# Branch projection inside attention: double-width weights in two buffers from block 5, five tanh rows, and merge's first weights loaded early

### Which function is being tuned?

```python
mod = silu(c) @ w_ada + b_ada            # shift, scale and gate rows, 6 x 2048
h = rms_norm(x, g_norm1) * (1 + scale1) + shift1
p = h @ w_in                             # x_rnn, gate_rnn, q, k, v, gm_rnn, gm_sb
hr = rg_lru(causal_depthwise_conv(x_rnn))
y_rnn = (gelu(gate_rnn) * hr) @ w_proj_rnn     # "branch projection", 1024 -> 2048
o_sb = stick_breaking_attention(q, k, v)       # 8 heads of 128
y_sb = o_sb @ w_proj_sb
merged = sigmoid(gm_rnn) * y_rnn + sigmoid(gm_sb) * y_sb
x = x + gate1 * (merged @ w_out)
# then the gated MLP with w_up and w_down
```

### Which lines change?

The shares of the woven groups over the heads change: v1 goes into heads 0 to 2 (6, 5, 5), ada into heads 3 to 7 (6, 6, 6, 7, 7), proj into all (4, 4, 4, 8, 8, 8, 8, 20). Blocks 0 to 4 of the projection keep the single buffer. From block 5 the weights come 256 columns at a time into two buffers in the place of the first values, V[0], which heads 0 to 3 read; so they wait for unit 160 (`c_O`). From the same block five rows hold the tanh values instead of three. Merge's first 256 columns of w_proj_sb have a buffer of their own in the same place, loaded at the end of attention, and GpSimd's merge loads wait for less. Some semaphores of the two norm stages are shared, which changes no wait's meaning.

```diff
-    share_v1 = (8, 8, 0, 0, 0, 0, 0, 0)
-    share_ada = (0, 0, 5, 5, 5, 5, 6, 6)
-    share_proj = (0, 0, 9, 9, 9, 9, 9, 19)
+    share_v1 = (6, 5, 5, 0, 0, 0, 0, 0)
+    share_ada = (0, 0, 0, 6, 6, 6, 7, 7)
+    share_proj = (4, 4, 4, 8, 8, 8, 8, 20)
...
+        LATE = 5
+        wpj2 = [A.alloc([128, 8, 256], BF16, off=V0_OFF + i * 4096) for i in range(2)]
+        wp_first = A.alloc([128, 8, 256], BF16, off=V0_OFF + 8192)
+        r_tr2 = [A.alloc([128, 512], F32, off=V0_OFF + 12288 + i * 2048) for i in range(2)] + r_tr
...
+            def load_pj2(n):
+                oc = LATE + 2 * n
+                width = min(256, D - oc * 128)
+                if n < 2:
+                    e.wait_ge(c_O, 160)
+                else:
+                    e.wait_ge(c_m, no[("proj", oc - 3, 3)] + 1)
+                e.dma_start(out=wpj2[n % 2][:, :, 0:width], in_=kcp(t["w_proj_rnn"][:, oc * 128:oc * 128 + width])).then_inc(s_wpj2[n], 16)
...
                 if what[0] == "qk" and what[3] == 3 and what[1] < 7:
                     load_wqk(what[2], what[1] + 1)
-                elif what[0] == "proj" and what[2] == 3 and what[1] < 15:
+                    if what[1] == 4 and what[2] == 0:
+                        load_pj2(0)
+                        load_pj2(1)
+                elif what[0] == "proj" and what[2] == 3 and what[1] + 1 < LATE:
                     load_pj(what[1] + 1)
+                elif what[0] == "proj" and what[2] == 3 and what[1] >= LATE and (what[1] - LATE) % 2 == 1 and what[1] + 3 < 16:
+                    load_pj2((what[1] - LATE) // 2 + 2)
...
+            e.dma_start(out=wp_first, in_=kcp(t["w_proj_sb"][:, 0:256])).then_inc(s_wpf, 16)
             e.dma_start(out=wg[0], in_=kcp(t["w_in"][:, 7168:7168 + 256])).then_inc(s_wg[0], 16)
...
+                        if ch == 15:
+                            e.wait_ge(c_O, 160)
+                            for k in range(2):
+                                load_tr(4 * LATE + k)
...
-            c_over(e)
+            e.wait_ge(c_O, 320)
+            e.wait_ge(c_sum, n_sum[319])
+            e.wait_ge(c_mW, n_diag[319])
+            e.wait_ge(c_qs, 64)
             for n in range(16):
                 load(n)
```

More of the change, by code:

```diff
@@ L247, in build_nc @@
         a_silu = sem("a_silu"); a_rt = sem("a_rt"); a_const = sem("a_const"); a_SC = sem("a_SC"); a_rd = sem("a_rd")
-        a_sq = sem("a_sq"); a_ln = sem("a_ln"); a_rs = sem("a_rs"); a_xn = sem("a_xn")
-        a_tr = sem("a_tr"); a_raw = sem("a_raw"); a_ada = sem("a_ada"); a_adm = sem("a_adm"); a_adr = sem("a_adr")
+        n_sq = sem("n_sq"); n_ln = sem("n_ln"); n_rs = sem("n_rs"); a_xn = sem("a_xn")
+        n_tr = sem("n_tr"); n_raw = sem("n_raw"); a_ada = sem("a_ada"); a_adm = sem("a_adm"); a_adr = sem("a_adr")
         a_mod = sem("a_mod"); a_affA = sem("a_affA"); a_affV = sem("a_affV")
@@ L280, in pe_a @@
                     if tt >= 2:
-                        e.wait_ge(a_raw, tt - 1)
+                        e.wait_ge(n_raw, tt - 1)
                     for kc in range(NKC):
                         ins = e.transpose(out=pairb(2 + step % 2)[:, kc, :], in_=xnr[tt % 2][:, kc * 128:(kc + 1) * 128], identity=identb)
-                    ins.then_inc(a_tr, 1)
+                    ins.then_inc(n_tr, 1)
                 if step % 2 == 0 and step < 16:
@@ L304, in act_a @@
                     if step >= 2:
[L305 to L310, removed]
+                        e.wait_ge(n_tr, step - 1)
+                    e.activation(out=xnr[step % 2], in_=xring[k], func=AF.Square, accum_out=small[0][:, k:k + 1]).then_inc(n_sq, 1)
+                    e.wait_ge(n_sq, step + 1)
+                    e.activation(out=small[1][:, k:k + 1], in_=small[0][:, k:k + 1], func=AF.Ln, scale=1.0 / D, bias=EPS).then_inc(n_ln, 1)
+                    e.wait_ge(n_ln, step + 1)
+                    e.activation(out=small[2][:, k:k + 1], in_=small[1][:, k:k + 1], func=AF.Exp, scale=-0.5).then_inc(n_rs, 1)
                 if step > 0:
                     tt = step - 1
-                    e.wait_ge(a_tr, tt + 1)
-                    e.activation(out=hT[:, :, tt * 128:(tt + 1) * 128], in_=pairb(2 + step % 2), func=AF.Copy).then_inc(a_raw, 1)
+                    e.wait_ge(n_tr, tt + 1)
+                    e.activation(out=hT[:, :, tt * 128:(tt + 1) * 128], in_=pairb(2 + step % 2), func=AF.Copy).then_inc(n_raw, 1)
             e.wait_ge(a_mod, 3)
             for tb in range(4):
-                e.wait_ge(a_raw, 4 * tb + 4)
+                e.wait_ge(n_raw, 4 * tb + 4)
                 sl = slice(tb * 512, (tb + 1) * 512)
@@ L338, in dve_a @@
             for step in range(16):
-                e.wait_ge(a_rs, step + 1)
+                e.wait_ge(n_rs, step + 1)
                 e.tensor_scalar(out=xnr[step % 2], in0=xring[step % 4], scalar1=small[2][:, step % 4:step % 4 + 1], scalar2=None, op0=ALU.mult).then_inc(a_xn, 1)
@@ L427, in free @@
                     else:
-                        e.wait_ge(a_raw, 16)
+                        e.wait_ge(n_raw, 16)
                 def proj(n, j, h):
@@ L570, in build_nc @@
         s_big = sem("wbig_in"); s_wa = slots("wada_in", 2); s_brow = sem("brow_in"); s_wpj = sem("wpj_in"); s_row = sem("row_out")
-        s_tr = slots("tr_in", 3); s_t1 = slots("t1_out", 3); s_os = slots("os_out", 2)
+        s_wpj2 = slots("wpj2_in", 2); s_wpf = sem("wpf_in")
+        s_tr = slots("tr_in", 3); s_t1 = slots("t1_out", 3)
+        s_tr2 = Slots([(sem("tr_in3"), 0), (sem("tr_in4"), 0)] + s_tr.after(4 * LATE))
+        s_t12 = Slots([(sem("t1_out3"), 0), (sem("t1_out4"), 0)] + s_t1.after(4 * LATE))
+        s_os = slots("os_out", 2)
         c_v0 = sem("c_v0"); c_v0c = sem("c_v0c")
@@ L597, in build_nc, with tr_buffer @@
         end_of_chain = {ch: max(i for i in range(len(units)) if chain_no[i] == ch) for ch in range(32)}
+        def tr_buffer(k):
+            if k < 4 * LATE:
+                return r_tr[k % 3], s_tr[k], s_tr.landed(k), s_t1[k], s_t1.landed(k)
+            n = k - 4 * LATE
+            return r_tr2[n % 5], s_tr2[n], s_tr2.landed(n), s_t12[n], s_t12.landed(n)
         def ada_piece(a):
@@ L660, in filler @@
                     elif kind == "proj":
-                        e.wait_ge(s_wpj, 16 * (what[1] + 1))
-                        e.wait_ge(b_dve, B_DVE)
+                        n = (what[1] - LATE) // 2
+                        if what[1] < LATE:
+                            e.wait_ge(s_wpj, 16 * (what[1] + 1))
+                            e.wait_ge(b_dve, B_DVE)
+                        else:
+                            e.wait_ge(s_wpj2[n], s_wpj2.landed(n))
                     else:
@@ L670, in filler @@
                     elif kind == "proj":
-                        lhs, rhs = wpj[:, kc, :], gT[:, kc, what[2] * 512:(what[2] + 1) * 512]
+                        n, half = divmod(what[1] - LATE, 2)
+                        lhs = wpj[:, kc, :] if what[1] < LATE else wpj2[n % 2][:, kc, half * 128:half * 128 + 128]
+                        rhs = gT[:, kc, what[2] * 512:(what[2] + 1) * 512]
                     else:
@@ L793, in group @@
                     k = 4 * what[1] + what[2]
-                    e.wait_ge(s_tr[k], s_tr.landed(k))
-                    e.scalar_tensor_tensor(out=r_tr[k % 3], in0=r_tr[k % 3], scalar=1.0, in1=src, op0=ALU.add, op1=ALU.mult).then_inc(c_free, 1)
+                    tr, s_in, v_in, _, _ = tr_buffer(k)
+                    e.wait_ge(s_in, v_in)
+                    e.scalar_tensor_tensor(out=tr, in0=tr, scalar=1.0, in1=src, op0=ALU.add, op1=ALU.mult).then_inc(c_free, 1)
                 else:
@@ L867, in load_tr @@
                 oc, tb = divmod(k, 4)
-                if k >= 3:
-                    e.wait_ge(s_t1[k], s_t1.landed(k - 3))
-                e.dma_start(out=r_tr[k % 3], in_=tr_scr[oc][:, tb * 512:(tb + 1) * 512]).then_inc(s_tr[k], 16)
+                before = k - 3 if k < 4 * LATE else k - 5
+                if k >= 4 * LATE + 2 and before < 4 * LATE:
+                    before = [j for j in range(4 * LATE - 3, 4 * LATE) if j % 3 == k - 4 * LATE - 2][0]
+                tr, s_in, _, _, _ = tr_buffer(k)
+                if k >= 3 and k not in (4 * LATE, 4 * LATE + 1):
+                    _, _, _, s_st, v_st = tr_buffer(before)
+                    e.wait_ge(s_st, v_st)
+                e.dma_start(out=tr, in_=tr_scr[oc][:, tb * 512:(tb + 1) * 512]).then_inc(s_in, 16)
             def load_brow(r):
@@ L886, in sp_c @@
                         e.wait_ge(c_free, step[1] + 1)
-                        e.dma_start(out=t1_scr[what[1]][:, what[2] * 512:(what[2] + 1) * 512], in_=r_tr[k % 3]).then_inc(s_t1[k], 16)
-                        if 3 <= k + 2 < 64:
+                        e.dma_start(out=t1_scr[what[1]][:, what[2] * 512:(what[2] + 1) * 512], in_=tr_buffer(k)[0]).then_inc(tr_buffer(k)[3], 16)
+                        if 3 <= k + 2 < 4 * LATE:
                             load_tr(k + 2)
+                        elif k >= 4 * LATE - 2 and k + 4 < 64:
```

(44 more changed lines are left out.)

### What does the profiler show before the change?

How to read it: one execution, slowest core, us unless ns; L and a number is a source line. 1 busy time by engine, 2 the same in 40 slices (tenths; PEclk the granted TensorE clock), 3 DMA queues, 4 the chain that set the end, 5 groups by cost and what they waited for, 6 DMA issues and landing times.

```text
span 4222.8 us, 52020 instructions; the slowest of 8 cores (4171.1 to 4222.8 us)
## 1 busy us (share of the span) xinstructions
PE 3876.2 (92%) x18400; PEld 1785.8 (42%) x18400; DVE 1366.6 (32%) x1996; ACT 1141.2 (27%) x1657; POOL 284.7 (7%) x292
## 2 busy tenths in 40 slices
PE   2599999988987868989999999999999998999999
PEld 1244444444443433434444444444444443444444
DVE  1334443444544421223543333333333331111111
ACT  3433332676765641000331111111111110000000
POOL 0100000000100100010000000000000001110010
PEclk8799999999998989999999999999999999999999
DMA  9977652227886878796633223333333326879671
GB/s 207 151 95 75 70 65 47 25 37 118 124 126 99 135 134 145 127 167 145 179 111 52 46 45 55 55 55 55 55 52 55 55 45 129 170 137 213 136 148 51
DMA packets 497513, 421.80 MB, mean 100 GB/s; under 512 B 127696, under 2 KB 441328, under 8 KB 490864
## 3 DMA queue, kind: packets, MB, share of 16 engines
q0 software_dynamic: 410368, 218.65, 42.1%
q1 hardware_dynamic: 59056, 164.17, 13.1%
q10 hardware_dynamic: 27840, 35.66, 2.7%
HBM read 546.86 MB, written 90.19 MB: 151 GB/s over the span
## 4 chain that ended last, share of the span: by engine, by line
PE 85%; DMA 9%; another core or an unknown queue 2%; issue 2%; ACT 1%; DVE 1%; POOL 0%; DVEq 0%; ACTq 0%; SPq 0%; POOLq 0%
PE ps L203 56%; PE ps L1388 15%; PE ps L674 9%; DMA arena<-w_proj_rnn 3%; DMA arena<-w_in 2%; DMA arena<-w_ada 1%; PE ps L706 1%; DMA arena<-w_down 1%; PE ps L697 1%; PE ps L709 1%; PE ps L724 1%; DMA arena<-tr_scr 0%; PE ps L1109 0%; PE ps L452 0%
## 5 line engine op out<-in xcount | busy, mean ns | idle before, releaser
L203 PE MATMUL ps<-arena 128*128 128x512 bf16 x11136 | 2437.1, 382 | 153.7 <-DMA arena<-w_ada 111.7
L203 PEld LDWEIGHTS ps<-arena 128*128 128x128 bf16 x11136 | 1094.0, 98 | 1484.3 <-issue 192.2
L1388 PE MATMUL ps<-arena 128*128 128x512 bf16 x3072 | 669.2, 381 | 20.7 <-DMA arena<-w_down 19.2
L674 PE MATMUL ps<-arena 128*128 128x512 bf16 (+1 forms) x2304 | 575.9, 366 | 116.7 <-DMA arena<-w_proj_rnn 102.9
L1388 PEld LDWEIGHTS ps<-arena 128*128 128x128 bf16 x3072 | 301.2, 98 | 388.7 <-issue 31.1
L674 PEld LDWEIGHTS ps<-arena 128*128 128x128 bf16 x2304 | 226.3, 100 | 335.9 <-issue 140.9
L1281 ACT ACTIVATE arena<-arena 128x1024 f32<-128x1024 f32 x96 | 110.2, 1148 | 664.9 <-DVE arena L1301 664.9
L1301 DVE SCALAR_TENSOR_TENSOR arena<-arena 128x1024 f32<-128x1024 f32 x192 | 246.6, 1284 | 20.8 <-DVE arena L1301 0.9
L1424 DVE TENSOR_TENSOR arena<-ps,arena 128x512 f32<-128x512 f32 x64 | 43.9, 686 | 598.4 <-PE ps L1388 598.4
L1277 ACT ACTIVATE arena<-ps 128x1024 f32<-128x1024 f32 x96 | 98.3, 1024 | 442.9 <-PE ps L203 442.9
L845 DVE TENSOR_TENSOR arena<-arena 128x512 bf16<-128x512 bf16 (+3 forms) x288 | 109.2, 379 | 329.8 <-PE ps L709 270.6
(11 more groups left out here) (118 smaller groups left out, 1872.4 us busy)
## 6 DMA issues: line engine op xcount, KB each, us to landing
arena<-w_up POOLq DMA_DIRECT2D x48, 1024.0 KB, 13.1
arena<-w_down POOLq DMA_DIRECT2D x96, 512.0 KB, 12.5
arena<-x SPq DMA_DIRECT2D x32, 1024.0 KB, 13.0
arena<-w_ada POOLq DMA_DIRECT2D x32, 1024.0 KB, 13.9
arena<-w_in POOLq DMA_DIRECT2D x48, 512.0 KB, 10.3
act_scr<-arena SPq DMA_DIRECT2D x48, 384.0 KB, 3.1
arena<-act_scr ACTq DMA_DIRECT2D x12, 1536.0 KB, 29.3
arena<-w_ada POOLq DMA_DIRECT2D x8, 2048.0 KB, 78.6
```

The source lines that it names most:

```text
L203: ins = e.matmul(out_ap, lhsT=lhs(k), rhs=rhs(k), start=(k == 0), stop=(k == n - 1))
L674: ins = e.matmul(dst, lhsT=lhs, rhs=rhs, start=(kc == 0), stop=(kc == gsize[g] - 1))
L1388: ins = e.matmul(bank((i % 2) * 4 + tt), lhsT=act_slots[T % 2][:, kc, tt * 128:(tt + 1) * 128], rhs=wd[k_load % NWD][:, k, :], start=(kc = ...
```

### What were the times without the change?

| what | value |
|---|---|
| time, median of 3 | 4238.93 us |
| profiled execution | 4224.36 us, its span 4222.8 us (core 3) |
| TensorE busy over the span | 92% |
| TensorE busy, 716 to 825 / 825 to 935 us | 101.13 of 109 / 107.96 of 110 us |
| TensorE busy in the six stretches of 110 us from 935 to 1595 us | 85.86, 100.55, 92.02, 85.93, 88.26, 76.62 us |
| granted clock in the same six | 0.91, 0.96, 0.92, 0.89, 0.90, 0.85 |
| DMA share in the same six | 0.85, 0.80, 0.85, 0.62, 0.86, 0.74 |

### Faster or slower?

Faster: a run takes 1.6% less time than it did.

The kernel after takes 4167.35, 4170.07 and 4171.73 us; the ratio to the kernel before is 0.9844, 95% interval 0.9822 to 0.9867, about 66 us (1.6%) less, where 104 us (2.5%) had been forecast and a gain of over 2% given a chance of 0.68. The slowest core of the profile after is core 7; the profile before showed core 3.

What follows compares the result with a forecast made beforehand. The prediction took TensorE to set the time, with DMA interrupting it. Its terms, 103 + 15 + 35 + 10 - 5 - 18 - 35 = 105 us gained, gave 4135 us, between 4090 and 4185 us.

Steps and rivals of the forecast that it cites:

- the clock's: Attention: fewer stops lift the clock, so about 530 us of matmul work at mean clock 0.905 shrinks by 35 us.
- the rows': Last head: five tanh rows instead of three remove about 15 us of waiting on tr_scr.
- the waits for loads: Attention: w_proj_rnn stops save at most 103 us, against charges of 5, 18 and 35 us.
- The stops for w_proj_rnn go: Attention, from block 5 on: double-width buffers filled well ahead remove the single buffer's stops, 103 us at most.
- 5 us left for block 4: Early projection blocks, spread over four heads: landings mostly fit between them, with 5 us of waiting left for block 4.
- a stop of about 18 us at the start of head 4: Start of head 4: about five loads issued together, after waiting for head 3, cause a new stop of about 18 us.
- Stops on w_ada and w_in: Last five heads: all 32 w_ada pieces there cost 35 us in w_ada and w_in stops and unrecovered clock.
- The merge gains some 10 us: Merge: the early 0.5 MB load and earlier start give some 10 us; the o_scr load still has to land.
- The way to the other side: Last five heads: DMA paces w_ada pieces at 20.6 us, giving 4300 us; chance of slower by over 2% 0.04.

### Why the gain came as forecast in kind, and smaller in size

**The main cause of the gain: the double-width weights in two buffers.** TensorE's waits for w_proj_rnn fell from 97.9 to 17.1 us (mean of the cores), and the kernel from 4238.93 to about 4170 us, ratio 0.9844 (0.9822 to 0.9867). The new spread of the groups with the old single buffer gave a ratio of 1.001 (0.997 to 1.0051) and attention of 853.0 us; with the buffers in place attention takes 784.3 us, and 790.8 us with three tanh rows instead of five, at the same time for the kernel. Whether the second buffer or the double width does more was not tested.

The forecast was 104 us faster, chiefly from attention: 95 us there and 10 us at the merge. Attention gave 48 us (832.6 to 784.3). Two terms of the sum were too large, the clock's and the rows'; the waits for loads came out close. Point by point, as means of the eight cores where no core is named:

- *The stops for w_proj_rnn go, at most 103 us, with 5 us left for block 4 and a stop of about 18 us at the start of head 4.* Right in size: 81 us went. On core 3 block 4 still stops TensorE for 7.0 us, and the stops at the start of head 4 add up to 17.9 us, of which 9.2 us are for w_proj_rnn. The reason given for that stop, loads held up in GpSimd's ordered queue, was wrong in part: with the hold removed the time was the same (ratio 0.9821, 0.9732 to 0.9909) and a single stop of 18.15 us stood there. The buffers lie in the place of the first values and cannot be filled before head 3 ends, and what lands just before them only changes whose landing TensorE waits for.
- *Fewer stops lift the clock, and matmul work shrinks by 35 us.* This step failed by size. TensorE's busy time in attention fell by 7.7 us (699.1 to 691.4). Of the kernel before and of the kernel after, over the whole kernel on core 3:

```profile
PE 3876.2 (92%) x18400; PEld 1785.8 (42%) x18400; DVE 1366.6 (32%) x1996; ACT 1141.2 (27%) x1657; POOL 284.7 (7%) x292
```

```profile
PE 3862.0 (94%) x18400; PEld 1783.7 (43%) x18400; DVE 1362.8 (33%) x1996; ACT 1139.1 (28%) x1657; POOL 280.0 (7%) x287
```

  The same 18400 matmuls take 14 us less on this core; on core 7 they take 4 us more (3871.1 and 3875.5 us). The forecast took the mean clock of 0.905 over stretches that were one fifth idle and applied it to the busy time. A granted clock averaged over a stretch counts the idle time of the stops too. In attention of the kernel before the granted clock is at its lower level, one half, for 123 us, and TensorE is busy in only 61 us of them; afterwards it is 80 us and 42 us. An estimate from these: if matmuls take twice as long at half the clock, all of the lower clock cost 61 / 2 = 30 us of busy time before, less than the 35 us that were to come back, and the 18 us that went are worth 9 us.
- *Five rows instead of three remove about 15 us of waiting on the tanh rows in the last head.* This step failed. In the last head of the kernel before TensorE waits only 9.9 us behind VectorE, so there were no 15 us to win, and it stops 31 to 42 us for w_proj_rnn, during which the rows arrive. With the new spread alone, stops and three rows kept, the waits behind VectorE there are 13.0 us; with the stops gone they are 32.5 us with three rows and 20.7 us with five. Over all of attention the waits behind VectorE rose from 26.8 to 33.8 us in spite of five rows. The two more rows do take 12.6 us off those waits (46.4 us with three), but with three rows the kernel takes 4159.97 to 4176.28 us (ratio 0.9841), no more than with five. Two things keep these waits up: with half of each w_ada load left out they are 25.3 us, and with each row asked for one group later, so that SyncE waits for an older store before it issues a row, 20.9 us (one profile).
- *Stops on w_ada and w_in, and clock that does not come back, cost 35 us, since 32 pieces of w_ada fall in five heads instead of six.* Right in kind and near in size. Those two waits grew by 32.5 us, part of it in the stop of head 4 (8.7 us on core 3), which the forecast had in its 18 us. Spreading the pieces over six heads again, with the buffers kept, shortened attention by 24 us (782.6 to 759.0 on the same four cores) and gave 4141.01 to 4154.34 us. Loading only half of each piece shortened it by 45 us, to 738.9 us, and gave 4112.39 and 4122.18 us.
- *The merge gains some 10 us.* Near: 12 us (419.6 to 407.5). The stop for w_proj_sb is gone and one of 4.3 us for w_in is left on the slowest core. But 8 of these 12 us also appeared with the spread of the groups alone, so how much the early load brings by itself was not isolated.

Sum for attention: 81 + 8 - 32.5 - 7 = 49.5 us, against 48 us measured. The clock gave 27 us less than forecast and the rows 22 us less (15 forecast, 7 lost); these two make up the 47 us that attention missed, within 2 us. The measured 4170 us still lies between the 4090 and 4185 us forecast, owing to the width of that range.

**What took part of the gain back: DMA engines that became full.** With the stops gone, TensorE asks for the same bytes in less time, and for all w_ada in five heads. In the stretch from 1155 to 1375 us the DMA share of core 3 is 1.00 to 1.04, 0.93 with six heads, and 0.65 to 0.67 with half of each w_ada load. The Trainium skill, page "DMA: Bandwidth & Descriptors", section "Issuing engines are not separate DMA queues", says that DMAs issued by ScalarE, SyncE or GpSimd all run on the same 16 DMA engines and interleave. The runs agree: halving the w_ada loads, which GpSimd issues, made the stores of 256 KB that SyncE issues land in 3.9 us instead of 8.1 us (core 3, 1150 to 1375 us).

So the new spread of the groups is the weak part of the change: by itself it lengthened attention by 20 us (and shortened the merge by 8 us), and with the buffers in place, going back to the old spread of w_ada and the values makes the faster kernel (4141.01 to 4154.34 us).

The way to the other side, that DMA sets the pace of each w_ada piece at 20.6 us, did not come about: on core 3 the 32 pieces were issued from 1012 to 1488 us, one every 15.4 us, two in flight.

### What carries over to other kernels?

When TensorE stops for a single weight buffer, add up those stops, and take them as the gain. For the clock's part, count only the time in which the engine is busy at the lower clock: at a granted clock of one half about half of that is the most that can come back (30 us here by that estimate), and a mean clock over stretches that hold the stops gives too much. Ask also what the stops hide: a second input that arrives just in time during them (here the tanh rows in the last head) becomes the next wait. Before a second buffer is added, add up what the DMA engines will carry once the stops are gone: here a share of 0.8 with a fifth of the time idle became a share of 0.94 to 1.05, and then spreading the large loads evenly over the stage was worth more than the order of issue or further buffers (24 us of attention, against nothing measurable for two more rows or for a freed queue).

### What did the runs show of the hardware that was not expected?

- In attention the granted clock was at one half for 123 us of the kernel before, and TensorE was busy in only 61 us of them. So a mean granted clock says little about what the lower clock costs: raising it from 0.93 to 0.95 over attention was worth 7.7 us of 699 us of busy time.
- A stop removed in one place of a stage whose DMA engines are full comes back in another: with the rows asked for one group later the waits behind VectorE fell from 33.8 to 20.9 us, and those for w_ada rose from 36.3 to 46.7 us (one profile).
- With 11 stops left instead of 12 the single buffer's wait grew, from 102.9 to 111.2 us on core 3. From 1020 to 1560 us its loads landed in 13.2 us instead of 12.0 us (medians, 11 and 14 loads); that is part of it, and the rest is open.
- Between two traces of core 3 the granted clock over 1155 to 1265 us is 1.00 in both the kernel after and the one with six heads, while the DMA share is 1.00 and 0.93: in that stretch full DMA engines did not go with a lower clock of TensorE.
